# Hybrid decoder trunk: the residual stream token by token, and a different pairing of the stages

### What is the reference?

```python
x = x + mamba2_mixer(rms_norm(x, a_norm))     # in_proj 1024->6176, conv, SSD scan, gated group norm, out_proj 2048->1024
x = x + conv_ffn(x, f_norm[0])                # "FFN 0"
k, v = rms_norm(x, kv_norm) @ w_kv + b_kv     # shared keys and values; k normed and rotated
q = rms_norm(x, b_norm) @ w_q + b_q           # 16 heads of 64; q normed and rotated
x = x + sliding_window_sink_attention(q, k, v, sinks) @ w_o + b_o     # window 128
x = x + conv_ffn(x, f_norm[1])                # "FFN 1"

def rms_norm(x, g):
    return x * lax.rsqrt(jnp.mean(x * x, axis=-1, keepdims=True) + EPS) * g

def conv_ffn(x, norm_g, w_in, conv_w, conv_b, w_down):
    gate, val = jnp.split(rms_norm(x, norm_g) @ w_in, [2816], axis=-1)
    return (jax.nn.silu(causal_dwconv(gate, conv_w, conv_b)) * val) @ w_down
```

### What does the change do?

The residual is kept with the tokens on the partitions (`xR`, four tiles 128x1024 per block). A norm is done by token tile (`tnorm`): ScalarE squares with a running sum, takes logarithm and exponential of one column, and scales the tile into bf16; TensorE transposes eight 128x128 blocks into one PSUM bank, and VectorE multiplies by the gain on the way to SBUF. The down-projection, the attention's out-projection and the mixer's out-projection take the activations as the stationary operand and 512 columns of weights as the moving one, so that they yield token tiles; the weights are laid out for that. The residual is loaded and stored without transposes. The bias of the out-projection is added by GpSimd.

The mixer is split in two, `mixer_steps` (up to the gated norm) and `mixer_out` (the out-projection). Attention and its out-projection alternate by token tile. The order of the stages, and the plan of the rings with it, is new; attention of the last block uses the mixer's buffers and ring. The first loads are put in another order, some of them behind others.

```diff
+    xR = K.sb("xR", [128, 2, 4, D], F32)
...
+    def tnorm(src, t, thread, htk, bank, outs):
+        ss = nss[:, thread, t:t + 1]
+        K.act(htk, src, AF.Square, accum=ss)
+        K.act(ss, ss, AF.Ln, bias=epsb[:, 0:1], scale=1.0 / D)
+        K.act(ss, ss, AF.Exp, scale=-0.5)
+        K.act(htk, src, AF.Copy, scale=ss)
+
+        def trs():
+            pb = ps[:, bank(), :].bitcast(BF16).rearrange("p (c n) -> p c n", c=8)
+            for c in range(8):
+                K.tr(pb[:, c, :], htk[:, c * 128:(c + 1) * 128], ident)
+            for dst, g in outs:
+                K.tt(dst[:, :, t * 128:(t + 1) * 128], pb,
+                     cst[:, g:g + 8].unsqueeze(2).to_broadcast([128, 8, 128]), OP.mult)
+        return later(2, trs)
...
+    xload(0, 0)
     K.dma("sp", cst[:], cst_d, "c0")
     K.dma("sp", cm[:], cm_d, "c1")
+    for t in range(1, 4):
+        last = xload(0, t)
+    for j in range(1, 4):
+        mring.gate[j] = last
...
+                    if b == 0 and i == 5 and 2 <= g < 6:
+                        last = K.all_ops[-1]
+                        fring.gate[g - 2] = last
+                        xload(1, g - 2).deps.append(last)
...
+    def mixer_out(b):
+        solo = (b == 0)
+        groups = [range(0, 8), range(8, 16)] if solo else [range(16)]
+        bo = Banks([0, 1, 2, 3] if solo else [0])
...
+                            K.mm(ps[:, bk, :], ybuf[:, k, t * 128:(t + 1) * 128], w[:, k % 4, :], start=(k == 0), stop=(k == 15))
...
+                            later(1, lambda: K.tt(v, v, ps[:, bk, :], OP.add))
...
+    fh.proj, fh.sc, fh.o, fh.d, fh.wo = [1, 2, 3, 4, 5, 6, 7], [2, 4], 6, 7, [1]
...
+    mh.proj, mh.sc, mh.o, mh.d, mh.wo = [0, 1, 2, 3], [0], 2, 3, [0, 1]
...
+            bd = Banks(ids)
+            for h, groups in ((0, ((0, 8), (8, 16), (16, 22))), (1, ((0, 6), (6, 14), (14, 22)))):
+                for lo, hi in groups:
+                    for t in range(4):
...
+                                K.mm(ps[:, bk, :], uF[:, k, t * 128:(t + 1) * 128], w[:, n % 4, :], start=(k == 0), stop=(k == NFC - 1))
...
+                for t in range(4):
+                    K.tt(x[:, t, :], x[:, t, :], bob, OP.add, eng="pool")
...
     FL.run(mixer_steps(0))
-    for b in range(NBLK):
-        if b + 1 < NBLK:
-            FL.run(weave(rest_steps(b), mixer_steps(b + 1)))
-        else:
-            FL.run(rest_steps(b))
+    FL.run(mixer_out(0))
+    for b in range(NBLK - 1):
+        front = ffn_steps(b - 1, 1) if b >= 1 else []
+        FL.run(weave(front + ffn_steps(b, 0), mixer_steps(b + 1)))
+        FL.run(weave(attn_steps(b), mixer_out(b + 1)))
+    FL.run(ffn_steps(NBLK - 1, 0))
+    FL.run(weave(ffn_steps(NBLK - 2, 1), attn_steps(NBLK - 1)))
+    FL.run(ffn_steps(NBLK - 1, 1))
```

More of the change, by code:

```diff
@@ L28 @@
 SWITCH = 300
-M_TILES = [("dt",)] + [("in", g, k) for g in range(8) for k in range(3)] + [("outp", oc) for oc in range(8)]
+M_TILES = [("dt",)] + [("in", g, k) for g in range(8) for k in range(3)] + [("outp", s) for s in range(8)]
 F_GATE = {}
@@ L46, in _ffn_tiles @@
     return [("fin", l, n) for n in range(NFC)] + [("fdn", l, n) for n in range(11)]
-F_TILES = (_ffn_tiles(0) + [("wk",), ("wv",)] + [("wq", n) for n in range(4)] + [("wo", n) for n in range(4)] + _ffn_tiles(1))
+A_TILES = [("wk",), ("wv",)] + [("wq", n) for n in range(4)] + [("wo", n) for n in range(4)]
+F_TILES = _ffn_tiles(0) + A_TILES + _ffn_tiles(1)
+TILE = {key: t for t, key in enumerate(M_TILES + F_TILES)}
 NTILE = len(M_TILES) + len(F_TILES)
@@ L368, in tr, with act @@
                         cost=250.0 if _f32(in_) else 80.0)
-    def act(self, out, in_, func, bias=None, scale=1.0):
+    def act(self, out, in_, func, bias=None, scale=1.0, accum=None):
         rd = [in_]
+        wr = [out]
         kw = {}
+        if accum is not None:
+            kw["accum_out"] = accum
+            wr.append(accum)
         if bias is not None:
@@ L380, in act @@
         c = (200.0 if isinstance(scale, (int, float)) else 360.0) + 0.8 * _n(out)
-        return self.add("act", lambda e: e.activation(out, in_, func, **kw), rd, [out], cost=c, tab=TABLE.get(func, 0))
+        return self.add("act", lambda e: e.activation(out, in_, func, **kw), rd, wr, cost=c, tab=TABLE.get(func, 0))
     def tt(self, out, in0, in1, op, eng="dve"):
@@ L778, in build, with f_plan, t4, xload @@
     for b in range(NBLK):
[L779 to L782, removed]
+        for key in M_TILES:
+            mring.add((b,) + key, TILE[key], b == 0)
+    for key in A_TILES:
+        mring.add((NBLK - 1,) + key, TILE[key], False)
+    def f_plan(b, keys):
+        for key in keys:
+            fring.add((b,) + key, TILE[key], b == 0)
+    for b in range(NBLK - 1):
+        f_plan(b, _ffn_tiles(0) + A_TILES)
+        if b < NBLK - 2:
+            f_plan(b, _ffn_tiles(1))
+    f_plan(NBLK - 1, _ffn_tiles(0))
+    f_plan(NBLK - 2, _ffn_tiles(1))
+    f_plan(NBLK - 1, _ffn_tiles(1))
+    def t4(v):
+        return v.rearrange("p (a n) -> p a n", n=512)
     def t16(v):
         return v.rearrange("p (a n) -> p a n", n=128)
-    K.dma("sp", cf[:], cf_d, "c2")
-    for tl in range(4):
-        K.dma("sp", xin(tl), x_d[tl * 128:(tl + 1) * 128, :], f"xin{tl}")
+    def xload(b, t):
+        return K.dma("sp", xR[:, b % 2, t, :], x_d[b * TB + t * 128:b * TB + (t + 1) * 128, :], f"xin{b % 2}{t}")
+    xload(0, 0)
     K.dma("sp", cst[:], cst_d, "c0")
     K.dma("sp", cm[:], cm_d, "c1")
+    for t in range(1, 4):
+        last = xload(0, t)
+    for j in range(1, 4):
+        mring.gate[j] = last
+    K.dma("sp", cf[:], cf_d, "c2")
     K.dma("sp", SL[:].rearrange("p a b n -> p (a b n)"), slc_d, "c3")
@@ L811, in rstd @@
         K.act(dst, dst, AF.Exp, scale=-0.5)
[L813 to L827, removed]
+    def tnorm(src, t, thread, htk, bank, outs):
[12 more added lines that the diff above has]
+        return later(2, trs)
+    G_A, G_F, G_KV, G_B = 0, (8, 16), 24, 32
     def conv(acc, pb, taps, bias, fix, halo):
@@ L858, in mixer_steps, with nrm @@
         yb = 7 if solo else 3
-        xT = xT2[:, b % 2]
         S = []
-        st = Stats(yb, msq, D)
         hs = {}
[L863 to L885, removed]
+        htk = Cs[:].rearrange("p (a b) n -> p a (b n)", b=2)
+        for t in range(4):
+            def nrm(t=t):
+                if b >= 2 and t >= 2:
+                    K.dma("sp", xst[:, t % 2, :], x_d[t0 + t * 128:t0 + (t + 1) * 128, :], f"xst{t % 2}")
+                src = xst[:, t % 2, :] if b >= 2 else xR[:, b % 2, t, :]
+                hs["n", t] = tnorm(src, t, 0, htk[:, t % 2, :], b_in, [(hM, G_A)])
+            S.append((600.0, nrm))
         def dt1():
+            for t in range(4):
+                FL.ensure(hs["n", t])
             w = mring.get((b, "dt"))[:, 0:768].rearrange("p (a n) -> p a n", n=96)
@@ L1153, in mixer_steps @@
[L1153 to L1179, removed]
-        return S
[L1182 to L1186, removed]
-        S = []
[L1188 to L1204, removed]
-            bk_ = Banks(ids)
-            norm_apply([(hF[:, c, :], c, C(f"f_norm{l}", c)) for c in range(8)])
+        S.append((0.0, lambda: FL.ensure(gy[7]["n"])))
@@ new lines, in mixer_steps, with begin, f @@
+        return S
+    def mixer_out(b):
+        solo = (b == 0)
+        x = xR[:, b % 2]
+        S = []
+        def begin():
+            if b >= 2:
+                for t in range(4):
+                    xload(b, t)
+        S.append((0.0, begin))
+        groups = [range(0, 8), range(8, 16)] if solo else [range(16)]
+        bo = Banks([0, 1, 2, 3] if solo else [0])
+        for h in range(2):
+            cur = {}
+            for ks in groups:
+                for t in range(4):
+                    def f(h=h, ks=ks, t=t, cur=cur):
+                        if ks[0] == 0:
+                            cur[t] = bo()
+                        bk = cur[t]
+                        for k in ks:
+                            key = (b, "outp", 4 * h + k // 4)
+                            w = t4(mring.get(key))
+                            K.mm(ps[:, bk, :], ybuf[:, k, t * 128:(t + 1) * 128], w[:, k % 4, :], start=(k == 0), stop=(k == 15))
+                            if t == 3 and k % 4 == 3:
+                                mring.free(key)
+                        if ks[-1] == 15:
+                            v = x[:, t, h * 512:(h + 1) * 512]
+                            later(1, lambda: K.tt(v, v, ps[:, bk, :], OP.add))
+                    S.append((213.0 * len(ks), f))
+        return S
@@ new lines, in build @@
+    class Half:
+        pass
+    fh = Half()
+    fh.thread, fh.ring, fh.hkv, fh.q, fh.fa, fh.tail, fh.sq, fh.qn, fh.h = 1, fring, uF, hF, facc, \
+        [uTail[:, n, :] for n in range(3)], fsq, fln, hF
+    fh.proj, fh.sc, fh.o, fh.d, fh.wo = [1, 2, 3, 4, 5, 6, 7], [2, 4], 6, 7, [1]
+    mh = Half()
+    mh.thread, mh.ring, mh.hkv, mh.q, mh.fa, mh.tail, mh.sq, mh.qn, mh.h = 0, mring, ybuf, hM, macc, \
```

(193 more changed lines are left out.)

136 lines of the change are left out of this document (42 added, 94 removed).

### Where does the old version spend its time?

The page is one execution under the profiler, slowest core; times in us unless marked ns, Lnnn a source line. Parts: engine busy times, 40 slices in busy tenths (PEclk is TensorE's granted clock), DMA queues, the critical chain, the costliest instruction groups (busy, mean ns, idle before and its releaser), DMA issues.

```text
span 2187.2 us, 34293 instructions; the slowest of 8 cores (2154.8 to 2187.2 us)
## 1 busy us (share of the span) xinstructions
PE 1918.7 (88%) x9710; PEld 859.6 (39%) x9896; DVE 1403.7 (64%) x2484; ACT 1258.9 (58%) x2124; POOL 169.1 (8%) x309
## 2 busy tenths in 40 slices
PE   4787799987798899998789999899789999987898
PEld 2333344433244344444334444444324444442344
DVE  2788478768677337667867725886867734655461
ACT  3489476558857335545895815566786733326431
POOL 0121110111011100000000100000000000000000
PEclk9899899999899997889999999999999999997899
DMA  9788689995299983444225444544224443431243
GB/s 212 166 189 180 156 194 237 222 226 136 59 201 251 204 240 112 136 131 126 78 69 155 163 138 161 161 143 134 90 58 136 145 133 128 158 122 53 68 154 135
DMA packets 107029, 325.89 MB, mean 149 GB/s; under 512 B 14304, under 2 KB 32224, under 8 KB 106848
## 3 DMA queue, kind: packets, MB, share of 16 engines
q1 hardware_dynamic: 91152, 266.55, 37.5%
q0 software_dynamic: 15696, 57.15, 16.7%
HBM read 314.10 MB, written 66.72 MB: 174 GB/s over the span
## 4 chain that ended last, share of the span: by engine, by line
PE 72%; ACT 10%; issue 7%; DVE 6%; DMA 5%; SPq 0%; ACTq 0%; DVEq 0%; POOL 0%; POOLq 0%
PE ps_ps L349 66%; PE ps_ps L362 4%; ACT sb_facc L381 3%; DMA sb_ring_fw<-w 2%; PE ps_ps L367 2%; ACT L381 2%; DVE sb_macc L397 2%; DMA sb_cm<-cm 1%; DMA w<-sb_ring_fw 1%; DMA sb_ring_mw<-w 1%; ACT sb_Eb L381 1%; ACT sb_macc L381 1%; ACT sb_mln L381 1%; ACT sb_msq L381 0%; ACT sb_fln L381 0%
## 5 line engine op out<-in xcount | busy, mean ns | idle before, releaser
L349 PE MATMUL ps_ps<-sb_hF,sb_ring_fw 128*128 128x512 bf16 x2750 | 655.7, 388 | 21.3 <-DVE sb_facc L397 7.4
L349 PE MATMUL ps_ps<-sb_uF,sb_ring_fw 128*128 128x512 bf16 x1941 | 467.7, 384 | 17.5 <-ACT sb_facc L381 7.3
L349 PE MATMUL ps_ps<-sb_hM,sb_ring_mw 128*128 128x512 bf16 (+1 forms) x1522 | 410.7, 404 | 58.6 <-DVE sb_macc L397 19.1
L349 PEld LDWEIGHTS ps_ps<-sb_hF,sb_ring_fw 128*128 128x128 bf16 x2816 | 276.6, 100 | 353.9 <-issue 82.7
L397 DVE SCALAR_TENSOR_TENSOR sb_macc<-ps_ps,sb_cst,sb_macc 128x511 f32<-128x511 f32 (+2 forms) x384 | 284.5, 744 | 16.3 <-PE ps_ps L349 1.9
L349 PEld LDWEIGHTS ps_ps<-sb_uF,sb_ring_fw 128*128 128x128 bf16 x1984 | 192.0, 99 | 245.0 <-issue 41.4
L397 DVE SCALAR_TENSOR_TENSOR sb_facc<-ps_ps,sb_cst,sb_facc 128x511 f32<-128x511 f32 x352 | 260.0, 745 | 17.6 <-PE ps_ps L349 5.7
L381 ACT ACTIVATE sb_facc<-ps_ps,sb_cst 128x512 f32<-128x512 f32 x204 | 154.2, 764 | 192.2 <-PE ps_ps L349 178.9
L381 ACT ACT_TABLE_LOAD x176 | 225.8, 1283 | 59.7 <-PE ps_ps L349 36.3
L349 PEld LDWEIGHTS ps_ps<-sb_hM,sb_ring_mw 128*128 128x128 bf16 (+1 forms) x1568 | 152.2, 103 | 248.5 <-issue 126.3
L386 DVE TENSOR_TENSOR sb_xT<-sb_xT,ps_ps 128x512 f32<-128x512 f32 x96 | 65.6, 687 | 234.1 <-PE ps_ps L349 222.3
(11 more groups left out here) (148 smaller groups left out, 2137.7 us busy)
## 6 DMA issues: line engine op xcount, KB each, us to landing
sb_ring_fw<-w SPq DMA_DIRECT2D x228, 512.0 KB, 3.5
sb_ring_mw<-w SPq DMA_DIRECT2D x99, 512.0 KB, 4.4
sb_ring_fw<-w POOLq DMA_DIRECT2D x76, 512.0 KB, 10.1
w<-sb_ring_fw SPq DMA_DIRECT2D x76, 512.0 KB, 9.4
sb_ring_mw<-w POOLq DMA_DIRECT2D x33, 512.0 KB, 8.4
w<-sb_ring_mw SPq DMA_DIRECT2D x33, 512.0 KB, 6.0
sb_Er<-er_scr SPq DMA_DIRECT2D x32, 512.0 KB, 6.4
out<-sb_uF SPq DMA_DIRECT2D x16, 512.0 KB, 3.5
```

Source lines behind the costliest of these rows:

```text
L349: return self.add("pe", lambda e: e.matmul(out, lhsT, rhs, start=start, stop=stop), [lhsT, rhs] + ([] if start else [out]), [out], cost=ma ...
```

### What were the times without the change?

| | before |
|---|---|
| time, median of 3 | 2180.01 us (from 2179.39) |
| the profiled execution | 2189.22 us; span of its slowest core 2187.2 us |
| TensorE busy | 1918.7 us (88%) |
| VectorE busy | 1403.7 us (64%) |
| ScalarE busy | 1258.9 us (58%), 225.8 us of it in 176 table loads |
| chain that ended last | PE 72%, ACT 10%, issue 7%, DVE 6%, DMA 5% |
| mean granted clock, slowest core | 0.942 |

### What happened to the run time?

The kernel now needs 4.0% less time.

The kernel takes 2093.86 us against 2179.7 us before, a ratio of 0.9604 (95% interval 0.9585 to 0.9623): 4% faster. The forecast was 2084 us. In some executions of every kernel one half of the cores runs at a lower clock and the time is longer; ratios and profiles leave these out, while the times are medians of all executions, which changes a time by more than 1 us only for the changed kernel without the bias further down (2072.16 us, without them 2068.1).

The account below looks back on a forecast made before the run. The prediction took TensorE to set the pace, idling where attention met the scan and in the lone last attention. Its terms, 35 + 28 + 38 + 5 - 10 = 96 us off, gave 2084 us, range 2025 to 2155.

Parts of the forecast that it names:

- Less TensorE work: In norms and transposes: ones-matmuls (50 us) and fp32 transposes (33 us) go, bf16 transposes (44 us) come; about 38 us off.
- Extra waits: Per-tile logarithms and exponentials, possible table loads, one out-projection accumulator bank and solo norms before the last FFN 0: 10 us charged.
- The pairing: Scan beside FFN work, attention beside the out-projection: half of about 70 us of lost TensorE time back, 35 us.
- The last attention beside FFN 1: Last block's attention woven with FFN 1 of the block before: about 15 us idle and 10 to 15 clock, 28 us.
- the terms forecast for the order: Gains from re-pairing scan and attention, 35 us, and from weaving the last attention with FFN 1, 28 us.
- the terms for the residual: TensorE work 38 us off, 5 us from end transposes, copies and start weight waits, less 10 us of added waits.
- The path to a slower kernel: ScalarE limits beside FFNs, norm consumers stall some 8 us in 16 norms, overlap lost: about 2230 us; slower 0.07.

### Why was the prediction right, and where its sum was not?

The total was right, within 10 us: 2084 us forecast, 2093.86 measured. That it came so close is luck: the terms were wrong in size and their errors cancelled. Of the two places where the prediction looked for idle time of TensorE, the last attention was right; around the other three attentions the idle time hardly changed.

The main cause of the gain is the new order of the stages; without it the rest of the change gained nothing. In three steps from the kernel before: the token-by-token residual in the old order took the time from 2180 to 2191 us; the new pairing, with the last attention still alone, from 2191 to 2145; the last attention woven with FFN 1, from 2145 to 2094. This is one path; the steps were not measured in another order, and what the residual is worth in the new order was not run.

- *Less TensorE work, 38 us, "nearly all on the path".* This step failed. The work did go: on two cores with the same granted clock, 0.954, TensorE is busy 1915 us before and 1876 after. But with the residual in the old order the kernel was 11 us slower. On core 0 the work at full clock fell by 40 us (1827 to 1787), while the granted clock fell from 0.954 to 0.939, worth 30 us of busy time (1787/0.939 - 1787/0.954), and idle time rose by 23 us. Here work removed from the busiest engine was no gain, since the gaps around it grew. In the new order, where the clock is back at 0.954, the term may count in full. (The prediction priced all 256 fp32 transposes of before at 0.127 us; that holds for the 128 on the way out, those on the way in took 0.19 us. The net still came out as forecast.)
- *Extra waits, 10 us.* Too small. What the prediction did not see is the bias of attention's out-projection. Before, it was folded into VectorE's residual addition; now GpSimd adds it, four additions of 2.6 us per block, and VectorE's operations with two operands in SBUF wait behind each. Without the bias the kernel with the residual in the old order took 2172 us instead of 2191, with the bias on VectorE 2178; without it the changed kernel took 2072 instead of 2094. The norms by token tile are a second, smaller wait: in the changed kernel TensorE waits 14.3 us for one of the scaled tiles alone.
- *The pairing, 35 us of the 70 lost around attention.* The scan was to go beside FFN work and attention beside the out-projection, because ScalarE and VectorE seemed nearly full where the two met. The pairing was worth 46 us, but not in that way. Attention still leaves TensorE idle, 20 us in the two windows from 1045 to 1155 us, against 23 us before the change: beside the out-projection no other engine is full, so the load of ScalarE and VectorE is not what holds attention up there. (In the second window of before VectorE was not at 47 us or more of 55, as the prediction has it, but at 35.27; only ScalarE was near 48 in both.) From the residual in the old order to the new order with the last attention alone, idle time on core 0 falls from 274 us to 245 (2132.3 less 1887.05) and the clock rises from 0.939 to 0.946; where along the span this was won was not followed.
- *The last attention beside FFN 1, 28 us.* Right mechanism; putting it after FFN 1 again cost 51 us. The estimate took one 55 us window of the kernel before. Alone, in the new order, attention leaves 47 us of 120 idle at 0.50 to 0.92 of the clock; woven with FFN 1, the three 20 us windows from 1880 to 1940 us are full at full clock. But that lone attention had four PSUM banks and took 120 us, where with all eight, in the old order, it took 101. So some 20 of the 51 us may belong to the banks, and then about 31 to the weaving and 66 to the pairing; this split is an estimate that no run shows.

The terms forecast for the order, 35 + 28 = 63 us, measured 46 + 51 = 97, whichever way these are split; the terms for the residual, 38 + 5 - 10 = 33 us of gain, measured 11 us of loss. The two errors, 34 and 44 us, nearly cancel.

The path to a slower kernel, ScalarE as the limit beside the FFNs, did not come: its busy time rose by 70 us (1259 to 1328), with 18 more table loads, and in a window of FFNs beside the scan TensorE still ran 54.94 of 55 us.

Left open is why the kernel with the residual in the old order and no bias, whose idle time is that of the kernel before (249.5 and 251.4 us on core 0), was granted 0.944 and not 0.954 of the clock. That costs 20 us there. Windows of 110 us on core 0 show the lower clock beside attention, 0.91, 0.95 and 0.89 from 990 to 1210 and from 1540 to 1650 us against 0.95, 1.00 and 0.97 before; its cause was not found. Nor was the alternation of attention with its out-projection, which that kernel has too, taken out by itself.

### What carries over to other kernels?

Price a stage that is a chain of short steps by its whole length and by the clock it is granted, not by one window, and weave it with a stage that keeps TensorE full: this gave 51 us for one attention, of which some 20 may be the price of the fewer PSUM banks it had when alone. Work taken off the busiest engine is a gain only where the waits beside it do not grow: 40 us of it came with 11 us of loss here. Undo the parts one at a time, since a total that comes out as forecast says nothing about its terms, and give a part that is put back the same buffers and banks as before, or the step measures these too. An addition moved to an idle GpSimd is not free when VectorE works with two SBUF operands at the same time: here the bias on GpSimd cost 22 us of 2094, and in the old order 13 of the 19 us that it cost were the two engines meeting.

### What did the runs show of the hardware?

While GpSimd added two SBUF tiles of 128x1024 fp32 (2.6 us each), VectorE operations of 128x512 with two SBUF operands took 2.5 to 2.8 us instead of 0.69, and one of 128x3, about 0.17 us elsewhere, took 1.70 us; the next one, which started as that one ended, took 0.68 us; those with one operand in PSUM stayed at 0.68 us. The Trainium skill, "SBUF — State Buffer", section "Who interferes with whom", states that a VectorE instruction with two SBUF inputs contends with a GpSimd instruction that reads SBUF, and that one with at most one SBUF input does not, outside the modes in which VectorE uses two ports; the trace agrees, at 2.83 against 0.68 us. The same section calls the shared ports an exclusive lock; the trace agrees, since the 2.83 us are about the length of one addition. The same addition took 1.22 us on VectorE.

TensorE's clock followed its gaps where attention ran alone: in the 20 us up to 1910 us TensorE was fully busy and was granted 1.00, in the next 20 us it was busy 12.12 us and was granted 0.92, and in the 20 us after these, busy only 9.20 us, 0.50, its lower level of 1.2 GHz. So idle time cost more than itself there: a pair of score matmuls took 0.61 us at 1941 us and 0.39 us at 1959 us.
